# Softmax normalised after the product with V, in a two-layer diffusion trunk on one core

**Profiler page.** How to read it: one execution, slowest core, us unless ns; L and a number is a source line. 1 busy time by engine, 2 the same in 40 slices (tenths; PEclk the granted TensorE clock), 3 DMA queues, 4 the chain that set the end, 5 groups by cost and what they waited for, 6 DMA issues and landing times.

```text
span 2367.7 us, 24416 instructions
## 1 busy us (share of the span) xinstructions
PE 2024.5 (86%) x8692; PEld 1115.9 (47%) x8692; DVE 1063.0 (45%) x1710; ACT 867.1 (37%) x1415; POOL 226.0 (10%) x232
## 2 busy tenths in 40 slices
PE   3999988879869999999996799967888787777786
PEld 1444555555456676676674454434545322222222
DVE  0532246662268999999995204045424211011101
ACT  2221145551138888888884316112121100000000
POOL 2000010000000322222321000010000000000000
PEclk8999999999869999999998899988997899999998
DMA  9233221233248999999994311000026799999997
GB/s 324 55 110 143 85 71 54 96 103 142 109 189 308 366 384 374 368 387 372 373 341 168 116 36 36 0 0 0 0 107 240 295 403 404 404 403 410 406 412 278
DMA packets 79504, 525.15 MB, mean 222 GB/s; under 512 B 7025, under 2 KB 8080, under 8 KB 54864
## 3 DMA queue, kind: packets, MB, share of 16 engines
q1 hardware_dynamic: 66976, 486.55, 52.5%
q0 software_dynamic: 10960, 36.86, 5.8%
q10 hardware_dynamic: 1504, 0.86, 0.1%
HBM read 503.28 MB, written 20.99 MB: 221 GB/s over the span
## 4 chain that ended last, share of the span: by engine, by line
PE 63%; DMA 20%; DVE 8%; ACT 5%; issue 3%; SPq 1%; ACTq 0%; POOL 0%; DVEq 0%; POOLq 0%; PEldq 0%
PE PS L671 19%; DMA RING<-in_moe_w_down 17%; PE PS L808 8%; PE PS L957 6%; PE PS L626 6%; PE PS L929 3%; PE PS L724 3%; PE PS L566 2%; PE PS L1019 1%; PE PS L1014 1%; ACT XR L1568 1%; PE PS L865 1%; DVE STAT L1364 1%; PE PS L586 1%; PE PS L879 1%
## 5 line engine op out<-in xcount | busy, mean ns | idle before, releaser
L1197 DVE TENSOR_TENSOR WSPLIT<-RING,WSPLIT 128x1024 fp32r<-128x1024 f32 x384 | 448.5, 1218 | 38.0 <-ACT WSPLIT L1591 36.6
L1591 ACT ACTIVATE WSPLIT<-RING 128x1024 fp32r<-128x1024 f32 x384 | 399.2, 1062 | 98.7 <-PE PS L671 88.8
L671 PE MATMUL PS<-WSPLIT,XSPLIT 128*96 128x512 f32 x1536 | 367.6, 396 | 7.8 <-issue 4.4
L721 PE MATMUL PS<-RING,XR 128*64 128x512 f32 x1024 | 252.9, 646 | 78.7 <-DMA RING<-in_moe_w_gate 39.7
L671 PEld LDWEIGHTS PS<-WSPLIT,XSPLIT 128*96 128x96 f32 x1536 | 246.0, 163 | 116.7 <-DVE WSPLIT L1197 9.8
L808 PE MATMUL PS<-RING,UT 128*128 128x512 f32 (+1 forms) x480 | 191.2, 552 | 3.7 <-issue 1.9
L721 PEld LDWEIGHTS PS<-RING,XR 128*64 128x64 f32 x1024 | 74.3, 147 | 246.1 <-issue 132.0
L671 PE MATMUL PS<-WSPLIT,HSPLIT 128*96 128x512 f32 x768 | 186.4, 399 | 4.4 <-DVE WSPLIT L1197 4.3
L671 PEld LDWEIGHTS PS<-WSPLIT,HSPLIT 128*96 128x96 f32 x768 | 124.3, 163 | 63.8 <-DVE WSPLIT L1197 7.1
L1250 DVE TENSOR_TENSOR XR<-XR,PS 128x512 f32<-128x512 f32 x16 | 11.0, 688 | 318.2 <-PE PS L721 318.2
L957 PE MATMUL PS<-RING,UT 128*128 128x512 f32 x320 | 140.2, 595 | 1.3 <-issue 0.8
(11 more groups left out here) (236 smaller groups left out, 2259.1 us busy)
## 6 DMA issues: line engine op xcount, KB each, us to landing
RING<-in_moe_w_gate SPq DMA_DIRECT2D x64, 2048.0 KB, 12.2
RING<-in_moe_w_up SPq DMA_DIRECT2D x64, 2048.0 KB, 13.2
RING<-in_moe_w_down SPq DMA_DIRECT2D x64, 2048.0 KB, 10.8
RING<-in_ada_w SPq DMA_DIRECT2D x24, 2048.0 KB, 9.1
RING<-in_gla_w_in SPq DMA_DIRECT2D x6, 2048.0 KB, 8.2
RING<-in_attn_w_in SPq DMA_DIRECT2D x4, 2048.0 KB, 13.8
xhat<-XR POOLq DMA_DIRECT2D x10, 512.0 KB, 17.4
RING<-in_gla_w_out SPq DMA_DIRECT2D x2, 2048.0 KB, 10.7
```

The costliest lines, as they stand in the source:

```text
L671: last = mm(bank(out + nn)[0:NPAD, :], X[:, x_part, kk, :], w[:, w_part, nn * BW:(nn + 1) * BW], start=(kk == 0 and x_part + w_part == 0), ...
L721: last = mm(o.rearrange("p (x k) -> p x k", k=4), X, w.rearrange("p (x k) -> p x k", k=KD)[:, :, 4 * nn:4 * nn + 4], start=(kk == 0), stop ...
L1197: v.tensor_tensor(w[:, 1], RING[:, sl, k * D:(k + 1) * D], w[:, 0].bitcast(F32), ALU.subtract).then_inc(slot_free[sl] if k == 3 else s.low, 1)
L1591: a(WSPLIT[:, buffer_of(e, i), 0], RING[:, sl, k * D:(k + 1) * D], ACT.Copy).then_inc(s.high, 1)
```

**Old kernel.**

| | before |
|---|---|
| time, median of 3 runs | 2370.07 us (2365.12 to 2370.43) |
| the profiled execution's own time | 2369.47 us |
| its span | 2367.7 us |
| TensorE busy | 2024.5 us, 86% |
| VectorE, ScalarE busy | 1063.0 us, 867.1 us |
| mean granted TensorE clock | 0.938 |
| chain that ended last | TensorE 63%, DMA 20%, VectorE 8%, ScalarE 5% |
| 345 to 390 us (wide and narrow pairs): busy TensorE, VectorE, ScalarE | 39.04, 26.74, 22.86 of 45 us; clock 1.00 |
| 470 to 510 us (neighbourhood and narrow pairs): the same | 31.07, 24.58, 20.97 of 40 us; clock 0.91 |

**Reference program.**

```python
def gqa_softmax(q, k, v):                       # heads A: 8 query heads, 2 key heads, 64 wide
    s = jnp.einsum('btkgd,bskd->bkgts', qg, k).astype(jnp.float32) * (dh ** -0.5)
    p = jax.nn.softmax(s, axis=-1).astype(v.dtype)
    o = jnp.einsum('bkgts,bskd->btkgd', p, v)
...
# heads B: each latent token sees a window of 8 rows x 16 columns, with a bias, and the context
    s = jnp.concatenate([s_win.reshape(b, h, GRID_W, wr * wc), s_ctx], axis=-1)
    p = jax.nn.softmax(s, axis=-1).astype(v.dtype)
...
m = jnp.split((s_lat @ ada_w[layer] + ada_b[layer])[:, None, :], 6, axis=-1)   # modulation
```

**Change tried.** The probabilities are no longer multiplied by the inverse sums. TensorE takes the inverse sums of each pair as weights against the identity and so spreads them over 64 partitions for each head, in the other columns of bank 6; ScalarE copies that to SBUF (`SCALE`); VectorE multiplies it with the product as it evicts it, which ScalarE did by a plain copy before. The first 24 pairs are reordered: the 16 wide pairs first, then 8 narrow ones. Where neither of two neighbours is wide, the scores are made one pair ahead. The order within a step changes on all three engines, half of the narrow pairs' copies go from VectorE to ScalarE, the modulation is done in quarters of a chunk in single steps, and its weights use two slots of the ring.

```diff
-        plan += [(("ada", l, c), 5) for l in range(2) for c in range(12) if (0, 3) < (l, c) < (1, 8)]
+        plan += [(("ada", l, c), 5 if l == 0 or c % 2 == 0 else 1) for l in range(2) for c in range(12) if (0, 3) < (l, c) < (1, 8)]
...
-        ada_at |= {(3, 4 * i + 2): [x] for i, x in enumerate(ada_steps(1, range(4)))}
+        ada_pieces, ada_rest = [], list(range(1, 16, 2)) + list(range(16, 48))
+        for what, l, i in ada_steps(1, range(4)):
+            for piece in range(4 if what == "chunk" else 1):
+                at = ada_rest.pop(0)
+                ada_pieces.append((at, what, l, i, piece))
+            ada_at[(3, at)] = [(what, l, i)]
...
-            fulls = {2: ("dve",), 4: ("act", "act"), 6: ("dve", "dve", "act")}[len(keys)]
+            fulls = {2: ("dve",) if t == LT else ("act",), 4: ("act", "act"), 6: ("act", "dve", "dve")}[len(keys)]
...
-        pairs = [pair(p, t) for p in range(8) for t in TILE_ORDER]
+        pairs = [pair(p, t) for p in range(4) for t in range(LT)] + [pair(p, t) for p in range(4) for t in range(LT, TT)]
+        pairs += [pair(p, t) for p in range(4, 8) for t in TILE_ORDER]
...
+        SCALE = MROW[:, 0, 0:2 * P].rearrange("p (i q) -> p i q", i=2)
...
-                    pe.wait_ge(att.normal, normals_before(j) + (1 if u.wide or (u.n > 2 * P and f == 0) else 2))
-                    if u.wide and f:
-                        pe.wait_ge(att.normal_act, sum(w.wide for w in pairs[:j + 1]))
+                    pe.wait_ge(att.probs, 2 * j + (1 if u.n > 2 * P and f == 0 else 2))
...
+            def spread(j):
+
+                if j:
+                    pe.wait_ge(att.evac_mix, j)
+                pe.wait_ge(att.inverse, j + 1)
+                for x in range(2):
+                    at = 8 + 2 * (j % 2) + x
+                    last = mm(bank(6)[HD * x:HD * (x + 1), P:2 * P], SM[:, at:at + 1].to_broadcast([P, HD]), ident,
+                              start=True, stop=True)
+                last.then_inc(att.scale, 1)
+
             def mix(j):
 
                 u = pairs[j]
                 pe.wait_ge(att.evac_act, fulls_before(j + 1, "act"))
                 pe.wait_ge(att.evac_dve, fulls_before(j + 1, "dve"))
-                if j:
-                    pe.wait_ge(att.evac_mix, j)
+                pe.wait_ge(att.scale_out, j + 1)
                 for b, vt in enumerate(u.keys):
                     for x in range(2):
                         last = mm(bank(6)[HD * x:HD * (x + 1), 0:P], V[:, vt, u.v + HD * x:u.v + HD * (x + 1)],
                                   PROBT[:, j % 2, x, b * P:(b + 1) * P], start=(b == 0), stop=(b == len(u.keys) - 1))
                 last.then_inc(att.mixed, 1)
 
+            def ada_piece(i):
+
+                for at, what, l, c, piece in ada_pieces:
+                    if at != i:
+                        continue
+                    if what == "turn":
+                        ada((3, i))
+                        continue
+                    g = 12 * l + c
+                    if piece == 0:
+                        wait_full(pe, ("ada", l, c))
+                        pe.wait_ge(ada_s.rows, g)
+                        if g % 2 == 0:
+                            pe.wait_ge(ada_s.cols, g // 2)
+                    for k in (2 * piece, 2 * piece + 1):
+                        half = (k % 2) * ADA_W
+                        last = mm(bank(7)[half:half + ADA_W, :], SC[:, k, :], slot(("ada", l, c))[:, k, :],
+                                  start=(k < 2), stop=(k >= KD - 2))
+                    if piece == 3:
+                        last.then_inc(ada_s.product, 1)
+                        pe.drain().then_inc(free(("ada", l, c)), 1)
+
             for i in range(len(pairs) + 2):
-                if i < len(pairs):
+                if i == 0 or (i < len(pairs) and (pairs[i].wide or pairs[i - 1].wide)):
                     scores(i)
+                if i + 1 < len(pairs) and not pairs[i].wide:
+                    scores(i + 1)
+                if i >= 2:
+                    spread(i - 2)
+                if 1 <= i <= len(pairs):
+                    turn_probs(i - 1)
                 if i >= 2:
                     mix(i - 2)
-                if 1 <= i <= len(pairs):
-                    turn_probs(i - 1)
-                ada((3, i))
+                ada_piece(i)
...
+            def peaks(i, nbias):
+
+                u = pairs[i]
+                dve.wait_ge(att.scores, i + 1)
+                if u.near and not nbias:
+                    dve.wait_ge(bias_masked, 1)
+                for x in range(2):
+                    sc = probs_of(u, i, x)
+                    if u.near:
+                        nbias += 1
+                        v.tensor_tensor(sc[:, 0:256], sc[:, 0:256], BIAS[:, 2 * (u.p - 4) + x, u.t // (LT - 1), :],
+                                        ALU.add).then_inc(att.biased, 1)
+                        dve.wait_ge(att.biased, nbias)
+                    at = 2 * (i % 2) + x
+                    v.tensor_reduce(SM[:, at:at + 1], sc, X_AXIS, ALU.max, negate=True).then_inc(att.negmax, 1)
+                return nbias
+
+            def inverse(j):
+
+                dve.wait_ge(att.probs, 2 * j + 2)
+                if j >= 2:
+                    dve.wait_ge(att.mixed, j - 1)
+                v.reciprocal(SM[:, 8 + 2 * (j % 2):10 + 2 * (j % 2)], SM[:, 4 + 2 * (j % 2):6 + 2 * (j % 2)]
+                             ).then_inc(att.inverse, 1)
+
+            def evac_mix(j):
+
+
+                w = pairs[j]
+                dve.wait_ge(att.mixed, j + 1)
+                row, scale = UT[:, w.p, :], SCALE[:, j % 2, :]
+                grid, grid_scale = (b.rearrange("p (r x) -> p r x", x=NA_COLS) for b in (bank(6)[:, 0:P], scale))
+                if w.t >= LT:
+                    last = v.tensor_tensor(row[:, w.t * P:(w.t + 1) * P], bank(6)[:, 0:P], scale, ALU.mult)
+                elif not w.near:
+                    last = v.tensor_tensor(columns(row, NA_COLS * w.t, NA_COLS), grid, grid_scale, ALU.mult)
+                elif w.t < LT - 1:
+                    last = v.tensor_tensor(columns(row, NA_COLS * w.t + 8, NA_COLS), grid, grid_scale, ALU.mult)
+                else:
+                    v.tensor_tensor(columns(row, GRID_W - 8, 8), grid[:, :, 0:8], grid_scale[:, :, 0:8], ALU.mult)
+                    last = v.tensor_tensor(columns(row, 0, 8), grid[:, :, 8:16], grid_scale[:, :, 8:16], ALU.mult)
+                last.then_inc(att.evac_mix, 1)
+
             nbias = 0
-            for i in range(len(pairs) + 1):
-                if i:
-                    j = i - 1
-                    dve.wait_ge(att.probs, 2 * i)
-                    v.reciprocal(SM[:, 8 + 2 * (j % 2):10 + 2 * (j % 2)], SM[:, 4 + 2 * (j % 2):6 + 2 * (j % 2)]
-                                 ).then_inc(att.inverse, 1)
-                    dve.wait_ge(att.inverse, i)
-                    for x in range(1 if pairs[j].wide else 2):
-                        pr = PROB[j % 2][x][:, 0:pairs[j].n]
-                        v.tensor_scalar(pr, pr, SM[:, 8 + 2 * (j % 2) + x:9 + 2 * (j % 2) + x], None, ALU.mult).then_inc(att.normal, 1)
+            copied = 0
+            for i in range(len(pairs) + 2):
+                j = i - 1
+                ring = i and i < len(pairs) and (pairs[i].wide or pairs[j].wide)
+                while copied < i - 2:
+                    evac_mix(copied)
+                    copied += 1
+                if ring:
+                    inverse(j)
                 if i < len(pairs):
-                    u = pairs[i]
-                    dve.wait_ge(att.scores, i + 1)
-                    if u.near and not nbias:
-                        dve.wait_ge(bias_masked, 1)
-                    for x in range(2):
-                        sc = probs_of(u, i, x)
-                        if u.near:
-                            nbias += 1
-                            v.tensor_tensor(sc[:, 0:256], sc[:, 0:256], BIAS[:, 2 * (u.p - 4) + x, u.t // (LT - 1), :],
-                                            ALU.add).then_inc(att.biased, 1)
-                            dve.wait_ge(att.biased, nbias)
-                        at = 2 * (i % 2) + x
-                        v.tensor_reduce(SM[:, at:at + 1], sc, X_AXIS, ALU.max, negate=True).then_inc(att.negmax, 1)
-                if i:
+                    nbias = peaks(i, nbias)
+                if i and j < len(pairs) and not ring:
+                    inverse(j)
+                if i and j < len(pairs):
                     w = pairs[j]
                     if j >= 2:
                         dve.wait_ge(att.mixed, j - 1)
                             else:
                                 v.tensor_copy(PROBT[:, j % 2, x, first * P:(first + count) * P], bank(4 + g % 2)
                                               ).then_inc(att.evac_dve, 1)
+                if i >= 2 and not ring:
+                    evac_mix(i - 2)
+                    copied = i - 1
...
+            def evac_probs(j):
+
```

(79 more changed lines are left out.)

**Predicted.** The prediction took loops between engines to bound the attention stage, with TensorE becoming the limit for wide pairs. First half 20 plus second half 21 less 8 for waits gave 33 us saved: 2337 us, between 2320 and 2355.

**After the run.** The kernel now needs 0.58% less time.

| | before | after |
|---|---|---|
| time, median of 7 runs each | 2370.38 us (2365.12 to 2372.00) | 2355.67 us (2350.81 to 2361.14) |
| ratio of the times, 95% interval | | 0.9942 [0.9927, 0.9957] |
| the profiled execution's own time, its span | 2369.47 us, 2367.7 us | 2350.81 us, 2349.0 us |
| TensorE busy over the span | 2024.5 us, 86% | 2039.0 us, 87% |
| VectorE, ScalarE busy | 1063.0 us, 867.1 us | 1033.4 us, 855.3 us |

The medians differ by 14.7 us and the stage of the two profiled executions by 14.1 us. What follows the stage (the span less the stage's end) took between 1812.5 and 1828.4 us in the executions profiled for this study, with the same code in it, so the 3.9 us in the last row say nothing about the change.

A forecast was written before the change was run, and what follows sets the result against it.

The forecast's parts named there:

- No engine fills the stage; loops between engines set its pace.: Attention stage of the kernel before, 237.3 us: claimed that loops between engines, not a full engine, set its length.
- First half: Attention stage to 433.30 us: fewer wide-narrow hand-overs, 5.1 us per wide and 2.9 us per narrow pair, 20 us saved.
- 4.52 us apart: First half, kernel before: spacing of two wide pairs in a row, against 9.24 us for wide, narrow, wide.
- Second half: Attention stage, last 24 pairs: scores ahead and normalising off the path take 111.8 us to 90 us, 21 us saved.
- The loop named: Second half: remaining loop claimed to take about 4.2 us for a neighbourhood and 2.8 us for a context pair.
- The 8 us put on top: Attention stage: loss added for waits on the common bank and in the queues, spread behind eviction, exponential behind scale copy.
- Scores now run one pair ahead: Second half: scores made a pair early, counted with the moved normalising in the 21 us saved.
- leaves VectorE and the path between exponential and transpose: Second half: 34.7 us of normalising leave VectorE and that path, counted with scores ahead in the 21 us saved.
- The order of the pairs: First half: 16 wide pairs together, then 8 narrow, claimed to drop most hand-overs; within the 20 us saved.
- The added work: Attention stage: 96 spreads on TensorE, 13.8 us, 48 scale copies on ScalarE, 48 multiplying evictions on VectorE, mostly in per-pair figures.
- The fear for the other side: Attention stage: a serial loop stops the exponentials at each pair, kernel takes 2385 us; chance of slower 0.09.

**Why the prediction was wrong.**

The direction was right and the gain was overstated: 33 us were forecast, from 2370.07 to 2337 us, and the medians fell by 14.7 us. A pair below is two heads by 128 queries; it is wide with 768 keys and narrow with 256. The first half of the stage has the wide and narrow pairs of the first eight heads, the second half the pairs with a neighbourhood window and their narrow ones.

The main cause of the measured outcome: the change removed 28.0 us of TensorE's 42.6 us of idle time in the attention stage, and raised its busy time there by 13.9 us, to 208.6 of 223.2 us; 28.0 less 13.9 is the 14.1 us that the stage lost. Of the idle time that went, 17.7 us were the product with V waiting for ScalarE's copies and evictions (18.2 us before, 0.5 after). The added product, which spreads the inverse sums over the partitions, was then paid for almost in full. That was shown by leaving it out for 47 of 48 pairs, with all waits, copies and multiplies kept: the stage fell from 223.2 to 207.0 us and the kernel from 2355.67 to 2339.21 us.

- "No engine fills the stage; loops between engines set its pace." True of the kernel before, where TensorE was busy for 194.7 of 237.3 us. The forecast then never asked what the stage could be at the least. TensorE's busy time before, 194.7 us, and the 13.8 us that the prediction itself had for the spread make 208.5 us; measured after the change were 208.6 us busy. That these agree so closely is luck: the spread cost more than 13.8 us and the old work less than 194.7, as said below. The forecast's own terms leave 204.3 us for the whole stage, less than its TensorE work. This sum of 208.5 us alone would have put the largest gain at 28.8 us, with no wait left anywhere.
- First half, forecast 105 us from 125.5, so 20 us saved; measured 120.9, so 4.6 us. This is the step that failed most: TensorE's work per pair was mis-sized. A wide pair was taken at about 4.3 us of products and transposes; the timeline of the changed kernel has 4.97 us of them and a wait of 0.40 us for ScalarE's copy. Twelve transposes alone are 1.65 us of it, more than twice what twelve records of the product with V would be at 61 ns each. A quarter of a chunk of modulation weights was taken at 0.9 us and adds 0.98 us, the last of each chunk 1.17. A narrow pair was taken at 2.9 us and takes 3.16 with such a quarter. The two wide pairs "4.52 us apart" misled as well: such a step held the transposes or the product of a narrow pair, and a step with a wide pair's whole work takes 5.00 us even without the spread. With the new order alone on the kernel before, the first half took 120.0 us.
- Second half, forecast 90 us from 111.8, so 21 us saved; measured 102.3, so 9.5 us. The loop named (spread, scale copy, two exponentials, next scores) does not bind: ScalarE idled 89.0 us over the stage ahead of its scale copies, waiting for TensorE, which in this half was busy for 98.6 of 102.3 us. The term was sized by a loop, where the queue is the limit. The 8 us put on top for waits on the common bank were the other way off: the spread waited 1.6 us for evictions and the product 0.5 us for a scale copy, in the whole stage.
- "Scores now run one pair ahead" was counted as a gain. Without it the changed kernel's stage took 222.5 us, against 223.2 us with it, so no gain shows.
- The normalising "leaves VectorE and the path between exponential and transpose". It leaves VectorE, but leaving it out altogether in the kernel before took only 7.1 us off the stage, 0.5 of them in the first half. Its worth lies in what it allows. With the transposes moved ahead of the product and the normalising kept, the product's waits for ScalarE fell from 18.2 to 1.4 us, but TensorE waited 17.4 us for the multiplies and the stage took 241.3 us, 4.0 us more than before. With the whole change made except for this order, so the normalising behind the product and the product ahead of the transposes, the product waited 23.1 us for the scale copy and the stage took 255.9 us. Both together, in the whole change, give 223.2 us. So two parts that each do little or harm alone are needed together; the prediction had the order within a step nowhere in its sum. No kernel was run with these two parts and nothing else. Nor does a run put back the new order on VectorE and ScalarE, or the wide and narrow pairs' copies that moved between them: that this is what brought the transposes' waits for earlier copies from 12.0 to 6.0 us is likely and not shown.
- The order of the pairs: undone in the changed kernel, 225.8 us; alone on the kernel before, 233.6 us instead of 237.3. It is worth 2.6 to 3.7 us, not the larger part of 20. The modulation in pieces is worth 2.3 us (whole chunks: 225.5 us). Each of these differences is from one profiled execution of each kernel, and the intervals of the times with one of these parts undone overlap that of the whole change, so their sizes are rough.
- The added work was sized too small: 192 records of the spread at 72 ns, 13.8 us. In the queue they take 93 ns each, 0.37 us for a pair and 17.8 us for 48, and without them for 47 pairs TensorE was busy for 18.1 us less. Busy time rose by just 13.9 us because the rest of the work, at a higher granted clock (0.93 before and 1.00 after in the second half), took an estimated 7 us less, while quarter chunks cost 2.7 us more than whole ones. The forecast had neither of these.
- The fear for the other side, 2385 us by a serial loop through inverse, spread, scale copy, product and eviction, did not come true in the changed kernel. With the product put ahead of the transposes, the kernel took 2383.67 us. There the scale copy does hold up the product, but scores that wait for exponentials add to it, so the closeness of the two times is luck.

The Trainium skill, page "TensorE: Matmul & The Clock Gate", section "Back-to-back issue gap", has a sustained spacing of about 81 ns for matrix products of 128 columns in a stream with weight loads. This case's records lie on both sides of it: the product with V has 24 records in 1.46 us, 61 ns each, and the spread four in 0.37 us, 93 ns each, both at a granted clock of 1.00, so here the measured places in the queue decide.

**What to carry to other kernels.**

Before sizing what a shorter path or a better overlap brings, add up the busy time of the fullest engine in that stage and what the change adds to it: the stage can't end much sooner than that sum, and once idle time is gone nearly all that is added to that engine is paid (16.2 of 18.1 us here). The sum is not exact: where idle time had lowered TensorE's granted clock, its old work gets shorter too, here by an estimated 7 us. Moving a scaling from the operand to the product paid here only with the freed operand used at once, so the order within the step had to change with it (255.9 us for the stage without the new order, 223.2 with it). Test the parts alone as well, because two can be useless apart and needed together. Read the length of a pipelined step only where all its neighbours are of the same kind.

**What the runs showed of the hardware.**

TensorE's granted clock rose with the filling of its queue. In the kernel before, the second half of the attention stage had a mean of 0.93 and single stretches below it, as the windows and the timeline have it:

```profile
490.00:497.40 7.40, 7.40 (x54) 5.58 (x54) 2.83 (x9) 3.00 (x9) 0.00 (x0) 0.60 0.01 3
```

```profile
489.76 1.98 PE L879 MATMUL PS<-XR 128*64 128x128 f32 x16 [2.63 <-ACT XR L1761]
...
495.58 1.23 PE L879 MATMUL PS<-XR 128*64 128x128 f32 x16
```

and the changed kernel's timeline:

```profile
448.94 1.09 PE L892 MATMUL PS<-XR 128*64 128x128 f32 x16
```

Behind an idle time of 2.63 us the same 16 records of the product took 1.98 us at a granted clock of 0.50, the lower of the two levels, 1.2 GHz, and 1.23 us six microseconds later, with the clock rising; the changed kernel, at 2.4 GHz, has them in 1.09 us. After the change the clock of the second half is 1.00. So idle time on TensorE costs more than itself, and part of the 9.5 us by which the second half got shorter comes from that. It was not measured apart; the estimate for the whole stage is the 7 us above. The Trainium skill, page "TensorE: Matmul & The Clock Gate", section "What's actually happening", says that the throttled state is the default and that activity releases it. The rows of the second half agree with that, with 0.93 before and 1.00 after. A busy row alone does not tell the level, though: from 650 to 660 us, behind the attention stage of the kernel before, TensorE was busy for all of 10 us at a granted clock of 0.50.

A transpose of 128x128 float32 holds TensorE's queue longer than its one record suggests: in the changed kernel, at a granted clock of 1.00, four take 0.56 us from 351.63 to 352.19 us, 0.14 us each, against 0.12 us for a product with V of the same 128 columns, which counts as two records. Counting records alone halves the price of the transposes.
